# Two output units and two more feed-forward units split into halves in a two-layer transformer kernel

### What does this kernel compute?

```python
mod = silu_c @ w_ada[l] + b_ada[l]
shift_m, scale_m, gate_m, shift_f, scale_f, gate_f = jnp.split(mod, N_MOD, axis=-1)
...
o_diff = o_diff.reshape(b, s, DIFF_WIDTH)
...
o_mla = mla_attention(q_nope, q_rope, k_nope, k_rope, v_mla).reshape(b, s, MLA_WIDTH)

mix = jnp.concatenate([o_diff, o_mla], axis=-1) @ w_out[l]
x = x + gate_m[:, None, :] * mix

h = modulate(rmsnorm(x, g_norm_ffn[l]), shift_f, scale_f)
f = jnp.square(jax.nn.relu(h @ w_ff1[l])) @ w_ff2[l]
x = x + gate_f[:, None, :] * f
```

### What does the change do?

Units 2 and 3 of the output product are split by halves of the input like units 0 and 1. Their first halves run before those of units 0 and 1, are copied out to row buffers, and are gated and added to x on their own by a new function, `add_kept`, after output units 0 and 1. The pairs beside the heads call `pump` once instead of twice. Six feed-forward units instead of four start with a first half. From pair 3 of the last output unit to the norm `fill` places no modulation block, and then, as before, none of index 20 and up until the half units end. The lead that `fill` allows to blocks 14, 18, 15 and 19 goes from 2.0 to 3.5 us. The load of `g_final`, whose place the two new partial sums take, moves from feed-forward group 1 to group 2.

```diff
-AHEAD, SLACK = (3.0, 3.5, 2.0, 2.0), 0.0
+AHEAD, SLACK = (3, 3.5, 3.5, 2), 0.0
...
+    fpart += [region[:, c:c + 1024].rearrange("p (t d) -> p t d", t=2) for c in (6144, 7168)]
...
-            if raw_free[i] is None or (state["hold"] and adas[0][0] >= 20):
+            if raw_free[i] is None or (state["hold"] and adas[0][0] >= state["hold"]):
...
+    u_kept = units([("w_out", 512 * i, 512, (0, 8), lhsA) for i in (2, 3)])
     u_out = units([("w_out", 512 * i, 512, (0, 8), lhsA) for i in range(2)])
...
-    u_out += units([("w_out", 512 * i, 512, 16, lhsA) for i in range(2, 4)])
+    u_out += units([("w_out", 512 * i, 512, (8, 8) if i in (2, 3) else 16, lhsA) for i in range(2, 4)])
...
-    u_fh = units([("w_ff1", 512 * i, 512, (0, 8), lhsA) for i in range(4)])
+    u_fh = units([("w_ff1", 512 * i, 512, (0, 8), lhsA) for i in range(6)])
...
-        u_f1 += units([("w_ff1", 512 * (4 * g + i), 512, 16 if g else (8, 8), lhsA) for i in range(4)])
+        u_f1 += units([("w_ff1", 512 * (4 * g + i), 512, 16 if 4 * g + i >= 6 else (8, 8), lhsA) for i in range(4)])
...
+    kept = {}
+    for i, u in zip((2, 3), u_kept):
+        par, tok = run(u, steps=1, width=6)
+        r = take(rows)
+        kept[i] = r, evac(par, tok, 512, r.ap, ONE, *r.after)
     for u in u_out[0:2]:
-        run(u, steps=2, width=4, hi_i=4)
-    first_out = run(u_out[0], steps=2, width=6, lo_i=4)
+        run(u, steps=1, width=6, hi_i=4)
+    first_out = run(u_out[0], steps=1, width=6, lo_i=4)
...
+    def add_kept(j):
+
+        (r, tok), toks = kept[j], []
+        g_t = gate(0, j)
+        for t in range(2):
+            tm = pick(tmps)
+            k, ka = mark("gated"), mark("added_p")
+            step("gate_rows", tm.ap, r.ap[:, t, :], j, tok, tm.after, g_t, k)
+            step("add_rows", t, j, tm.ap, k, x_tok[j], "pool", ka)
+            tm.release(ka)
+            toks.append(ka)
+        r.release(k)
+        x_tok[j] = toks
...
-            run(u_out[3], hi_i=3)
+            run(u_out[3], hi_i=1)
             stats_now()
-            run(u_out[3], lo_i=3, hi_i=6)
-            state["hold"] = True
+            run(u_out[3], lo_i=1, hi_i=2)
+            state["hold"] = 20
...
-            got = run(u_out[3], lo_i=6)
+            run(u_out[3], lo_i=2, hi_i=3)
+            state["hold"] = 1
+            got = run(u_out[3], lo_i=3)
...
+        if j + 2 in kept:
+            add_kept(j + 2)
...
+    state["hold"] = 20
     for low in state["defer"]:
         low()
...
-            step("load_gfin", stage)
+        if g == 2:
+            step("load_gfin", fence())
...
-        for i in range(4 if g == 0 else 0):
+        for i in range(6 if g == 0 else 0):
...
-            if g == 0:
+            if ("fpart", 4 * g + i) in t_of:
                 ks = mark("summed")
-                step("sum_parts", G[2 * par:2 * par + 2], fpart[i], r.ap, tok, t_of["fpart", i], r.after, ks)
+                step("sum_parts", G[2 * par:2 * par + 2], fpart[4 * g + i], r.ap, tok, t_of["fpart", 4 * g + i], r.after, ks)
```

More of the change, by code:

```diff
@@ L381, in build @@
     raw_free = [[] for _ in raw_sem]
-    state = dict(slot=0, ring=NRAW + 4, split=0, nsplit=0, unit=0, hold=False, limit=None, defer=None, turn=0)
+    state = dict(slot=0, ring=NRAW + 4, split=0, nsplit=0, unit=0, hold=0, limit=None, defer=None, turn=0)
     pairs, used_up, fetched = {}, {}, {}
@@ L1215, in build @@
             bg.append(mem_keys(keys, t_keys))
-            step("load_gfin", stage)
+        if g == 2:
+            step("load_gfin", fence())
         lhs_f.ready = [None] * 8
-        for i in range(4 if g == 0 else 0):
+        for i in range(6 if g == 0 else 0):
             par, tok = run(u_fh[i], width=3)
             t_of["fpart", i] = evac(par, tok, 512, fpart[i], ONE, *stage)
-        state["hold"] = False
+        state["hold"] = 0
         for i in range(4):
@@ L1231, in build @@
             gfree[par] = [ks]
-            bg.append(relu2(r, ks, i, g == 0))
+            bg.append(relu2(r, ks, i, ("fpart", 4 * g + i) in t_of))
         if g == 3:
```

### What did one profiled run look like?

How to read it: one execution, slowest core, us unless ns; L and a number is a source line. 1 busy time by engine, 2 the same in 40 slices (tenths; PEclk the granted TensorE clock), 3 DMA queues, 4 the chain that set the end, 5 groups by cost and what they waited for, 6 DMA issues and landing times.

```text
span 2008.0 us, 24889 instructions
## 1 busy us (share of the span) xinstructions
PE 1935.3 (96%) x9258; PEld 1609.1 (80%) x9258; DVE 1312.6 (65%) x2067; ACT 946.8 (47%) x1448; POOL 128.8 (6%) x95
## 2 busy tenths in 40 slices
PE   7799899778999999999999999989999999999999
PEld 3378788557888888888888889889998888888887
DVE  4888888979699755555555556577667554555554
ACT  2455566534554344344434455456455444444442
POOL 0000000010001200200110021010000010100000
PEclk9999999889999999999999999999999999999999
DMA  8998686878889765555555546544545466666654
GB/s 333 390 398 322 230 276 213 284 271 312 288 310 329 273 198 181 196 190 189 189 190 188 189 141 212 188 131 150 176 141 177 147 210 189 193 192 188 194 177 178
DMA packets 128970, 447.79 MB, mean 223 GB/s; under 512 B 14289, under 2 KB 14673, under 8 KB 128465
## 3 DMA queue, kind: packets, MB, share of 16 engines
q1 hardware_dynamic: 124928, 433.74, 63.6%
q0 software_dynamic: 1712, 7.87, 1.1%
q10 hardware_dynamic: 2210, 4.61, 0.6%
HBM read 441.96 MB, written 4.19 MB: 222 GB/s over the span
## 4 chain that ended last, share of the span: by engine, by line
PE 89%; DMA 4%; DVE 4%; issue 1%; ACT 1%; POOL 0%; SPq 0%; ACTq 0%; DVEq 0%; POOLq 0%
PE g L1563 27%; PE g L1564 27%; PE g L1568 27%; DMA raw<-in_w_ada 2%; PE pT L1587 1%; PE pS L1587 1%; DVE raw L1923 1%; PE pO L1639 1%; PE g L1579 1%; PE pS L1657 0%; PE pT L1600 0%; ACT whi L1700 0%; DMA raw<-in_w_in 0%; PE pO L1587 0%; PE pS L1607 0%
## 5 line engine op out<-in xcount | busy, mean ns | idle before, releaser
L1918 DVE TENSOR_TENSOR wlo<-raw,whi 128x1024 fp32r<-128x1024 f32 (+4 forms) x554 | 657.0, 1193 | 503.8 <-ACT whi L1700 473.5
L1700 ACT ACTIVATE whi<-raw 128x1024 fp32r<-128x1024 f32 (+4 forms) x554 | 554.8, 1006 | 620.7 <-PE g L1568 568.2
L1563 PE MATMUL g<-whi,lhsA_hi 128*128 128x512 f32 (+4 forms) x1840 | 698.4, 381 | 28.1 <-issue 11.2
L1564 PE MATMUL g<-whi,lhsA_lo 128*128 128x512 f32 (+4 forms) x1840 | 686.4, 375 | 0.0
L1568 PE MATMUL g<-wlo,lhsA_hi 128*128 128x512 f32 (+4 forms) x1840 | 463.4, 374 | 3.1 <-DVE wlo L1918 3.1
L1563 PEld LDWEIGHTS g<-whi,lhsA_hi 128*128 128x128 f32 x1840 | 348.6, 189 | 85.7 <-issue 24.3
L1564 PEld LDWEIGHTS g<-whi,lhsA_lo 128*128 128x128 f32 x1840 | 349.1, 190 | 51.4
L1568 PEld LDWEIGHTS g<-wlo,lhsA_hi 128*128 128x128 f32 x1840 | 338.2, 189 | 58.0 <-DVE wlo L1918 3.6
L1563 PE MATMUL g<-whi,lhsF_hi 128*128 128x512 f32 x512 | 201.6, 394 | 0.0
L1564 PE MATMUL g<-whi,lhsF_lo 128*128 128x512 f32 x512 | 199.4, 389 | 0.0
L1918 DVE TENSOR_TENSOR wlo<-region,whi 128x1024 fp32r<-128x1024 f32 (+1 forms) x98 | 125.4, 1283 | 80.9 <-ACT whi L1700 77.2
(11 more groups left out here) (271 smaller groups left out, 1529.2 us busy)
## 6 DMA issues: line engine op xcount, KB each, us to landing
raw<-in_w_ff SPq DMA_DIRECT2D x183, 512.0 KB, 4.2
raw<-in_w_in SPq DMA_DIRECT2D x162, 512.0 KB, 4.1
raw<-in_w_ada SPq DMA_DIRECT2D x137, 512.0 KB, 5.3
region<-in_w_ff SPq DMA_DIRECT2D x73, 512.0 KB, 4.2
raw<-in_w_in SPq DMA_DIRECT2D x80, 384.0 KB, 3.2
raw<-in_w_out SPq DMA_DIRECT2D x59, 512.0 KB, 5.3
region<-in_w_ada SPq DMA_DIRECT2D x38, 512.0 KB, 6.0
raw_wide<-in_w_ada SPq DMA_DIRECT2D x17, 512.0 KB, 8.7
```

The lines of the kernel that those rows point to most:

```text
L1563: eng.matmul(o, p.xh[:, kk, t * P:t * P + P], h, start=p.first and kk == 0, stop=False)
L1564: eng.matmul(o, p.xl[:, kk, t * P:t * P + P], h, start=False, stop=False)
L1700: eng.activation(p.hi, p.raw, ACT.Copy).then_inc(p.hi_done[0], 1)
L1918: eng.tensor_tensor(p.lo, p.raw, p.hi.bitcast(F32), ALU.subtract).then_inc(p.lo_done[0], 1)
```

### How long did it take before?

| | |
|---|---|
| time, median of 3 runs | 2011.68 us (2010.24 to 2012.58) |
| the profiled execution, its own time | 2009.78 us |
| its span, mean granted clock | 2008.0 us, 0.987 |
| TensorE (PE) busy | 1935.3 us, 96% |
| VectorE (DVE) busy | 1312.6 us, 65% |
| ScalarE (ACT) busy | 946.8 us, 47% |
| GpSimd (POOL) busy | 128.8 us, 6% |
| DMA | 447.79 MB, mean 223 GB/s |
| a pair of an output unit on TensorE, first matmul to the next pair's (484.74 to 487.46 us) | 2.72 us |
| `wlo` of one pair on VectorE (at 482.21 us) | 1.22 us |
| one `gate_rows` product on VectorE (L2131, at 490.38 us) | 0.69 us |

### What was expected?

VectorE bounds the heads, TensorE the output product; moving 21.8 us of work into 16.3 us of waits saves at most about 16 us plus some slow clock, counted as 10 because lhsA_lo waits mostly stay: 2002 us, 1993 to 2010.

### What happened to the run time?

Run time went down by 0.51%.

The kernel takes 2001.47 us after the change (median of 6 runs, 1999.87 to 2003.22) against 2011.57 us before (6 runs): ratio 0.9949, 95% interval 0.9936 to 0.9962, so 10.1 us less. The profiled execution was the slowest of the six, 2003.22 us, with a span of 2001.3 us; that of before had 2008.0. The traces therefore have to account for 6.7 us.

What follows compares the result with a forecast made beforehand.

Steps and rivals of the forecast that it cites:

- What bounds the stretch: Beside the last heads: VectorE nearly full, 19.24 us of 20, TensorE busy 14.84 us at clock 0.83, so VectorE limits.
- the eight wlo: Beside the heads: eight more wlo of 1.22 us, 9.8 us on full VectorE, push modulation blocks into later half units.
- the ceiling: Beside the heads: 21.8 us of TensorE work moved into 16.3 us of waits; at most about 16 us can go.
- the waits for the normalised heads (`lhsA_lo`): TensorE from 394 us on: 5.8 us of waits for lhsA_lo_, said to come after the new filler and mostly stay.
- the filler: Eight output-product pairs, the MLA half of units 2 and 3, 21.8 us of TensorE work laid beside the last heads.
- The gap of 6.62 us at the norm: TensorE's wait behind the last output matmul: said to be the norm itself and to stay at 6.62 us.
- the strongest case for the other side: VectorE lengthens the heads by 9.8 us, waits stay, postponed blocks starve TensorE after the norm: 2017 us; slower given 0.12.
- The gating of the kept rows: Kept rows of the output product: four gate_rows of 0.69 us, which TensorE shouldn't feel.
- The hold at the norm: Holding modulation blocks back at the norm gains nothing: the late block ends at 490.40 us, the last matmul at 490.35.

Runs made afterwards that it cites:

- The output halves alone: Changed kernel with only the output units split, one pump a pair; four feed-forward halves, hold and lead as before the change: 2020.55 us, ratio 1.0063.
- more room but the old lead: Changed kernel, six feed-forward halves kept, lead back at 2.0 us: 2009.73 us, ratio 0.9998; with the hold at the last output pair also undone: 2013.02 us, 1.0011.
- room and lead: Kernel before with six feed-forward halves, the hold at the norm, the 3.5 us lead and the later load; output units as before: 2010.45 us, ratio 1.0007.

### Why the prediction came out right, and where its sum was wrong

**The main cause.** The 10.1 us come from eight pairs of the output product, 21.8 us of TensorE, done beside the last attention heads, where TensorE had waited. From 380 us to the end of the heads TensorE was busy 33.0 of 50 us before, at a granted clock of 0.86, and 48.2 of 51 us after, at 1.00. The heads end at about the same time as before (their last `lhsA_lo`, the rest that rounding leaves of the left factor, starts at 430.13 us, before 429.28), and the last output matmul ends 17.6 us earlier. But VectorE pays for it with modulation blocks pushed behind the norm, and by the end of the profiled execution 6.7 of the 17.6 us are left; and the gain is there at all only because those blocks were let run ahead. The output halves alone took 2020.55 us, slower than the 2010.13 of the kernel before beside them. The changed kernel with only the old lead of 2.0 us put back took 2009.73 (ratio to before 0.9998, interval 0.9988 to 1.0007). The other parts alone gain nothing: six feed-forward halves with hold and lead took 2010.45 us, the slower pumping alone 2012.09.

**What bounds the stretch: right, but only about half of the displaced work was counted.** VectorE is about as full beside the heads as before, and the eight extra wlo displaced modulation blocks: from 340 us to the last gating these fell from 62.5 to 41.5 us, and from there to the second halves they rose from 12.2 to 32.7. Up to the end of the heads 9.8 us of blocks went (38.4 to 28.6), as much as the prediction reckoned for the eight wlo. Another 11.1 us (24.1 to 12.9) left the output stage itself, which had become 14.9 us shorter and so had less room for blocks beside its pairs. The prediction had no term for these.

**How much goes: too low.** The prediction put the ceiling at about 16 us of waits and a few us of slow clock, and counted on 10, because the waits for the normalised heads (`lhsA_lo`) would come after the filler and stay. The ceiling held, but most of those waits went: the waits for `lhsA_lo` and for `whi` from 394 us to the norm, 10.5 us before, came down to 3.0. The filler stands ahead of them in order, so that TensorE comes to those heads later, when all but the last are done. The end of the output stage came 17.6 us earlier.

**What it costs: left out of the sum.** Three costs had been put at nothing. They offset the first error, so the predicted 2002 us was right by cancellation, which is luck.
- The gap of 6.62 us at the norm was to stay. It became 10.35 us: five modulation blocks stand between the last wlo and the last gating on VectorE, which works in its order. With these five held back too, the gap was 6.6 us again, and the wait at the second halves grew from 4.3 to 8.8 us; the time stayed at 2001.23 us.
- Blocks postponed past the norm were priced only in the strongest case for the other side, at 2017 us in all. They do starve TensorE: 4.26 us at the first second half, and then 5.7 us (568.44 to about 574.1) with matmuls 0.43 us apart in place of 0.23. With seven blocks left out, so that part of a scale isn't computed, about 8 us of VectorE at 1.15 each, the median fell by 8.0 us, to 1993.50, and the first second half was summed 7.6 us earlier (569.85 us for 577.43); the ratios, each to its own runs of before, differ by less, 0.9927 to 0.9949, 4.4 us. TensorE then waited nowhere between 500 and 650 us. So between the norm and the second halves it is now the modulation blocks that set the end. Each block costs VectorE's time and a transfer of 512 KB, and the DMA share is 0.98 and 1.03 in the two stretches from 520 to 560 us; leaving blocks out takes both away, so how much of it is VectorE and how much the transfers stays open. VectorE's busy time alone it is not: just before and behind the last block it stood idle for 2.34 and 4.41 us, waiting for `whi` of ScalarE that its order of work put first. No run changed that order.
- The gating of the kept rows, four products of 0.69 us on VectorE, was not to be felt. TensorE waited 1.9 us for a wlo behind it: the gating stood until 443.63 us, since its buffer was held by a GpSimd sum that waited for x to land, and beside GpSimd's sums two products took 2.31 us.

**The lead: not in the prediction at all.** It gave the diff's first line no term, and that line decides the outcome: 8.3 us by the medians, 2009.73 against 2001.47, and 9.9 by the ratios. With 2.0 us the placing rule admitted three blocks per four pairs, and VectorE idled beside the half units (15.20, 13.91 and 15.23 us busy in the three stretches of 20 us from 500 us on; 15.28, 19.44 and 15.83 with 3.5 us); the blocks left over then ran in a row while TensorE waited 14.7 us.

**The hold at the norm: right that it gains nothing.** Without it the kernel took 2002.67 us, and the intervals of the two ratios overlap (0.9949 to 0.9977 without, 0.9936 to 0.9962 with). The reason given, that the last block and the last output matmul end together, no longer held: after the change the blocks ended 3.8 us behind the matmul, and a gain there was lost again at the second halves.

### What carries over to other kernels?

Work that fills one engine's waits pushes other work out of a second engine that was full; ask when that other work is due, count it at the place where it is due, and see whether the rule that places it can use the room there. A part of a change that looks like a tuning constant can decide whether the rest pays: here the filler gained nothing alone, nor with more room but the old lead, and room and lead gained nothing without the filler. Filler and lead without the room were not run. When a forecast sum comes out right, check its terms too: here 17.6 us won and several lost stood behind a 10 that was expected for other reasons.

### What did the runs show of the hardware?

VectorE's two-input operations were slower while GpSimd was adding rows in SBUF. In the trace of after, three wlo in a row took 5.68 us beside such sums, and 3.49 at 518.04 us, when GpSimd was idle. The two sums took 3.91 us, and 2.53 at 442.26 us, when VectorE was idle for the first 1.4 us of them:

```profile
456.96 5.68 DVE L1945 TENSOR_TENSOR wlo<-raw,whi 128x1024 fp32r<-128x1024 f32 x3
...
518.04 3.49 DVE L1945 TENSOR_TENSOR wlo<-raw,whi 128x1024 fp32r<-128x1024 f32 x3
...
442.26 2.53 POOL L2336 TENSOR_TENSOR region<-region,tmp 128x512 f32<-128x512 f32 x2 [9.74 <-DMA region<-in_x]
...
456.51 3.91 POOL L2336 TENSOR_TENSOR region<-region,tmp 128x512 f32<-128x512 f32 x2 [0.63 <-DVE tmp L2158]
```

The Trainium skill's page SBUF — State Buffer, section Who interferes with whom, says that a VectorE instruction with two SBUF inputs contends with a GpSimd instruction that reads SBUF. This trace agrees: wlo has two such inputs, and three of them lost 2.2 us.

TensorE's clock was lower behind some short waits. Behind the wait of 4.26 us its matmuls start 0.43 us apart, at a granted clock of 0.50 from 568.44 to 574.10 us, and later 0.23 us apart, at 1.00. They also start 0.43 us apart behind waits of 2.72 and 1.95 us in the same trace (at 431.15 and 448.21 us), but 0.23 behind two waits of 1.98 us in the trace of before (at 417.35 and 423.59 us).

```profile
568.44:574.10 5.66, 5.66 (x13) 4.43 (x14) 3.88 (x6) 0.11 (x1) 0.00 (x0) 0.50 0.73 245
...
569.00 0.63 PE L1591 MATMUL g<-whi,lhsA_lo 128*128 128x512 f32 x1
569.43 0.63 PE L1590 MATMUL g<-whi,lhsA_hi 128*128 128x512 f32 x1
...
574.53 0.39 PE L1590 MATMUL g<-whi,lhsA_hi 128*128 128x512 f32 x1
574.76 0.39 PE L1591 MATMUL g<-whi,lhsA_lo 128*128 128x512 f32 x1
```

The Trainium skill's page TensorE: Matmul & The Clock Gate, Part 1, gives the clock two levels, 1.2 and 2.4 GHz. The granted clocks and the spacing here agree with the two.

By the spacing, those 5.7 us of matmuls would have taken about 3 us at the higher level, so the lower clock cost, by this estimate, a little under 3 us on top of the wait itself.
